# Layer 1's first shift and scale are multiplied in layer 0's routing, and one more half matrix is loaded ahead in each layer

## The edit

Pair 3's four chunks leave the list that is loaded and multiplied in the input projection of layer 0. They are loaded at the output projection, into places where four of the six matrices of experts 0 and 1 were loaded then, and multiplied by TensorE in the routing (two chunks before the prefix sums, two behind them), with a stationary matrix of 2 columns. Their sums are turned at the last expert. Expert 0's up and down and expert 1's gate and up are loaded once the chunk in their place is multiplied. The convolution's and the gMLP's buffers become one of 1 MB: in layer 0 it takes the first half of expert 3's up, in layer 1 the second half of expert 5's. For that, layer 0's last gates (two broadcasts of 512 KB) and the final gain (one) are loaded behind the experts. The diff, cut to its core:

```diff
@@ -149,6 +149,8 @@
+    DEFERRED = 3
+    PAIRS = (0, 1, 2, 4, 5, 3)
...
@@ -176,8 +178,8 @@
-        ybuf = sb("conv_y", [P, D])
-        vbuf = sb("gmlp_v", [P, D])
+        yvbuf = sb("conv_y_gmlp_v", [P, 2 * D])
+        ybuf, vbuf = yvbuf[:, 0:D], yvbuf[:, D:2 * D]
...
@@ -227,7 +229,11 @@
-            if l + 1 == DEPTH and isinstance(e, int) and e == 2 + RING and k1 <= HK:
+            if l + 1 == DEPTH and isinstance(e, int) and e == 2 + RING and k0 >= HK:
+                return yvbuf[:, :].rearrange("p (k f) -> p k f", k=HK)[:, k0 - HK:k1 - HK, :]
+            if l == 0 and isinstance(e, int) and e == RING and k1 <= HK:
+                return yvbuf[:, :].rearrange("p (k f) -> p k f", k=HK)[:, k0:k1, :]
+            if l + 1 == DEPTH and isinstance(e, int) and e == 2 + RING:
...
@@ -331,6 +337,8 @@
+            if m // 4 == DEFERRED:
+                a = (SLOT, 4096, 8192, SLOT + 4096)[m % 4]
...
@@ -407,7 +415,9 @@
-        g2q = ybuf[:, 0:Q]
+        sct_kept = modt[:, DEPTH - 1, 0, :, :]
+        deferred_sums = [qkbuf[:, a:a + Q] for a in (Q, 3328)]
+        g2q = wst[:, 0:2, :].rearrange("p h q -> p (h q)")
...
@@ -600,7 +610,7 @@
-        CHUNK_JOBS = {0: 4, 1: 5, 2: 6, 3: 7, 6: 8, 8: 9, 10: 10, 11: 11, 12: 12, 13: 13, 14: 14, 15: 15}
+        CHUNK_JOBS = {1: 4, 2: 5, 3: 6, 4: 7, 6: 8, 8: 9, 10: 10, 11: 11}
...
@@ -616,10 +626,14 @@
-            return 4 * (pair + 1) if pair < SUMMED[0] else 4 * SUMMED[0] + pair - SUMMED[0] + 1
+            return {0: 4, 1: 8, 2: 12, 4: 13, 5: 14, DEFERRED: 18}[pair]
...
-            return pb[pair if pair == 0 else 4 + pair % 2]
+            return pb[{0: 0, 1: 5, 2: 4, 4: 5, 5: 4, DEFERRED: 3}[pair]]
+
+        def copied_at(pair):
+
+            return PAIRS.index(pair) + 1
...
@@ -791,7 +806,7 @@
-            for m in (4, 16, 5, 6, 7, 17, "v", 8, 9, "c", 18, 10, 11, "z", 12, 19, 13, "u", 14, 15, "b"):
+            for m in (4, 16, 5, 6, 7, 17, "v", 8, 9, "c", 18, 10, 11, "z", 19, "u", "b"):
...
@@ -827,9 +842,11 @@
                 sp.dma_start(router_rows(l)[NT[l] * KD:(NT[l] + 1) * KD, :], norm2_g[l].rearrange("(k p) -> k p", p=P)).then_inc(s_rc.sem, 16)
-                load_expert(l, 1, l + 1, GATE)
                 if l == 0:
+                    load_mod(4 * DEFERRED)
                     load_mod(4 * LATE + 3)
+                else:
+                    load_expert(l, 1, l + 1, GATE)
                 early = GATE if l + 1 == DEPTH else ()
...
@@ -838,10 +855,12 @@
                 if l == 0:
-                    sp.wait_ge(s_modpe, pe_steps(NP - 1))
+                    sp.wait_ge(s_modpe, pe_steps(LATE))
                     sp.wait_ge(s_acc, 4 * len(SUMMED))
-                    load_expert(l, 0, l, UP + DOWN)
-                load_expert(l, 1, l + 1, UP)
+                    for part in range(1, 4):
+                        load_mod(4 * DEFERRED + part)
+                else:
+                    load_expert(l, 1, l + 1, UP)
                 sp.wait_ge(s_op.sem, s_op.at(l, 2 * NT[l]))
...
@@ -852,6 +871,12 @@
                     load_expert(l, 2, l + 2, UP)
+                    sp.wait_ge(s_modpe, pe_steps(LATE) + 1)
+                    load_expert(l, 0, l, UP)
+                    sp.wait_ge(s_modpe, pe_steps(LATE) + 2)
+                    load_expert(l, 0, l, DOWN)
+                    sp.wait_ge(s_modpe, pe_steps(DEFERRED))
+                    load_expert(l, 1, l + 1, GATE + UP)
                     sp.wait_ge(s_h2.sem, s_h2.at(l, NX))
...
@@ -861,14 +886,12 @@
                 sp.wait_ge(s_h2.sem, s_h2.at(l, NT[l]))
-                if l + 1 < DEPTH:
-                    for s in range(NT[l] // 2):
-                        sp.dma_start(vbuf[:, :] if s == 0 else ybuf[:, :], mod_part(l, s, 5)).then_inc(s_g2.sem, 16)
-                else:
+                if l + 1 == DEPTH:
                     for j in range(AHEAD):
...
                                      mod_d[l, 0, 5 * D + j * Q:5 * D + (j + 1) * Q].partition_broadcast(SLOTS)).then_inc(s_g2q, 16)
-                    sp.dma_start(vbuf[:, :], final_g.partition_broadcast(P)).then_inc(s_fg, 16)
+                    sp.wait_ge(s_we[(l + 2) % RING][UP[1]], weights_at(l, (l + 2) % RING, 1))
+                    load_expert(l, 2 + RING, l + 2 + RING, UP[1:])
                 if not early:
...
@@ -887,7 +910,7 @@
-                        load_expert_looped(l, expert_at(RING + j) if j < 2 else RING + j, l + j, 2, first, GATE + UP[:1] if j == 2 else ())
+                        load_expert_looped(l, expert_at(RING + j) if j < 2 else RING + j, l + j, 2, first, GATE + UP if j == 2 else ())
...
@@ -895,12 +918,13 @@
+                    load_fourth(UP[:1])
                     sp.wait_ge(s_hd, 16 * NT[l])
...
                     sp.wait_ge(s_gu[l], first)
-                    load_fourth(UP)
+                    load_fourth(UP[1:])
                     sp.wait_ge(s_d[l], first)
...
@@ -916,6 +940,8 @@
                                      for i in range(3, 6)]
+                    for s in range(NT[l] // 2):
+                        sp.dma_start(vbuf[:, :] if s == 0 else ybuf[:, :], mod_part(l, s, 5)).then_inc(s_g2.sem, 16)
                     first = sp.value_load(tab[l][0:1, NE - 2:NE - 1], min_val=0, max_val=NTILE)
...
@@ -926,6 +952,8 @@
                     load_expert(l + 1, 2, l + 3, GATE[:1])
+                else:
+                    sp.dma_start(vbuf[:, :], final_g.partition_broadcast(P)).then_inc(s_fg, 16)
             for t in range(NX):
...
@@ -1306,6 +1336,11 @@
                 silu(0)
+                act.wait_ge(s_inv, 2)
+                act.wait_ge(s_modpe, pe_steps(DEFERRED))
+                for i in range(2):
+                    ins = nc.scalar.copy(deferred_sums[i], mod_bank(DEFERRED)[:, i * Q:(i + 1) * Q])
+                ins.then_inc(s_mh, 1)
                 for T in range(1, AHEAD):
...
@@ -1315,6 +1350,7 @@
+                copy_turned(DEFERRED)
...
@@ -1348,26 +1384,27 @@
-            def modulate(m):
+            def modulate(m, first=0, last=3):
...
-                if c == 0 and pair >= 2:
-                    pe.wait_ge(s_mh, pair - 1)
-                    pe.wait_ge(s_modtc, n_turned(pair - 1))
+                if c == 0 and pair == 2:
+                    pe.wait_ge(s_mh, copied_at(0))
+                    pe.wait_ge(s_modtc, 1)
...
-                        mm = pe.matmul(mod_bank(pair)[32 * j:32 * j + 32, :], sct[:, 2 * c + k, :], wmodbuf(m)[:, k, j * MH:(j + 1) * MH],
-                                       start=(c == 0 and k == 0), stop=(c == 3 and k == 1), tile_position=(0, 32 * j))
+                        rows, by = (32, sct[:, 2 * c + k, :]) if pair != DEFERRED else (2, sct_kept[:, :, 2 * c + k])
+                        mm = pe.matmul(mod_bank(pair)[32 * j:32 * j + rows, :], by, wmodbuf(m)[:, k, j * MH:(j + 1) * MH],
+                                       start=(c == first and k == 0), stop=(c == last and k == 1), tile_position=(0, 32 * j))
...
-                pe.wait_ge(s_mh, pair - 1)
-                pe.wait_ge(s_modtc, n_turned(pair - 1))
+                pe.wait_ge(s_mh, copied_at(pair) - 1)
+                pe.wait_ge(s_modtc, 1)
...
@@ -1682,6 +1720,10 @@
                 logits(NT[l] - 1)
+                if l == 0:
+                    pe.wait_ge(s_og.sem, s_og.at(l, 2 * NT[l]))
+                    modulate(4 * DEFERRED + 1, 1, 3)
+                    modulate(4 * DEFERRED + 2, 1, 3)
...
@@ -1700,6 +1742,9 @@
                 mm.then_inc(s_lg.sem, 1)
+                if l == 0:
+                    modulate(4 * DEFERRED, 1, 3)
+                    modulate(4 * DEFERRED + 3, 1, 3)
...
@@ -1842,6 +1887,7 @@
                     if e == NE - 1:
+                        turn_mod(DEFERRED)
                         spread_last_tiles()
...
@@ -1849,6 +1895,7 @@
                     later_tiles(lo, hi, l + e, e // RING + 1)
+                pe.wait_ge(s_modtc, 2)
                 add_late(0, range(NLAST - 1))
...
```

More of the change, by code:

```diff
@@ L632, in n_turned @@
         def n_turned(upto):
-            return sum(turned(n) for n in range(upto))
+            return sum(turned(n) for n in PAIRS[:upto])
         def n_stored(upto):
-            return sum(not turned(n) for n in range(upto))
+            return sum(not turned(n) for n in PAIRS[:upto])
         def evacuated(jobs, upto, eng):
@@ L708, in load_mod @@
                 else:
-                    if m >= FIRST:
+                    if FIRST <= m < 4 * DEFERRED:
                         sp.wait_ge(s_modpe, m - 4 + 1 if m < FIRST + 2 else m - 2 + 1)
@@ L767, in load_expert_looped @@
                         continue
-                    if i == min(part for part in range(6) if part not in there):
+                    if i == DOWN[0]:
+                        sp.wait_ge(s_d[l], first)
+                    elif i == GATE[0]:
                         sp.wait_ge(s_gu[l], first)
-                    elif i == 4:
-                        sp.wait_ge(s_d[l], first)
                     if UP[0] in there:
@@ L802, in _ @@
```

(25 more changed lines are left out.)

## What the kernel has to compute

```python
def modulation(cvec, w_mod, b_mod):
    m = (jax.nn.silu(cvec) @ w_mod + b_mod)[:, None, :]
    return jnp.split(m, 6, axis=-1)

def trunk_layer(...):
    sh1, sc1, g1, sh2, sc2, g2 = mod_x
    csh1, csc1, cg1, csh2, csc2, cg2 = mod_c
    hx = rms_norm(x, norm1_g) * (1 + sc1) + sh1
    hc = rms_norm(xc, norm1_g) * (1 + csc1) + csh1
    ux, vx, bx, cx, zx, qx, kx, vvx = jnp.split(hx @ w_in, SPLITS, axis=-1)
    ...   # gMLP, gated convolution, attention, then w_out
    x = x + g1 * mix_x
    h2x = rms_norm(x, norm2_g) * (1 + sc2) + sh2
    ...
    y = grouped_moe(tokens, router_w, router_b, w_gate, w_up, w_down)   # 16 experts, top 2
    x = x + g2 * y[:b_ * n].reshape(b_, n, d)
```

## Where the time went without the edit

| | us |
|---|---|
| median of 3 runs (lowest, highest) | 940.4 (939.74, 941.55) |
| the profiled execution's own time | 942.59 |
| its span | 940.0 |
| TensorE matmul busy (share of the span) | 825.8 (88%) |
| VectorE busy | 409.0 (44%) |
| chain that ended last: DMA / TensorE | 48% / 42% |
| moved in all | 312.37 MB, mean 332 GB/s |

### Its profile

How to read it: one execution, slowest core, us unless ns; L and a number is a source line. 1 busy time by engine, 2 the same in 40 slices (tenths; PEclk the granted TensorE clock), 3 DMA queues, 4 the chain that set the end, 5 groups by cost and what they waited for, 6 DMA issues and landing times.

```text
span 940.0 us, 22149 instructions
## 1 busy us (share of the span) xinstructions
PE 825.8 (88%) x8895; PEld 497.2 (53%) x8895; DVE 409.0 (44%) x908; ACT 158.5 (17%) x389; POOL 109.8 (12%) x188
## 2 busy tenths in 40 slices
PE   3799999989998799999987786999997999997664
PEld 2236634456444467776754553787643555553332
DVE  1223623566735543343332137445628555553132
ACT  2311001354022011111110012313412000000001
POOL 2300100400012112222110223000001000000000
PEclk9799999999998899999998896999998999997777
DMA  9999995990265989999999994757647999999994
GB/s 369 390 392 380 358 383 191 403 415 20 89 269 221 368 333 418 419 409 418 412 415 411 398 397 136 226 223 288 221 174 291 367 413 412 417 421 418 419 414 173
DMA packets 70440, 312.37 MB, mean 332 GB/s; under 512 B 8496, under 2 KB 26192, under 8 KB 39648
## 3 DMA queue, kind: packets, MB, share of 16 engines
q1 hardware_dynamic: 56544, 288.45, 77.1%
q0 software_dynamic: 6240, 17.65, 5.0%
q10 hardware_dynamic: 7584, 5.19, 1.7%
HBM read 297.56 MB, written 13.80 MB: 331 GB/s over the span
## 4 chain that ended last, share of the span: by engine, by line
DMA 48%; PE 42%; DVE 4%; ACT 2%; issue 2%; SPq 1%; DVEq 0%; POOL 0%; ACTq 0%; POOLq 0%
DMA weight_ring<-in_w_gate_dram 20%; DMA weight_ring<-in_w_down_dram 11%; DMA weight_ring<-in_w_up_dram 10%; PE bank2to L1591 9%; PE bank L1506 7%; PE bank2to L1503 5%; DMA weight_ring<-in_w_mod_dram 5%; PE bank L1503 4%; PE bank L1719 3%; PE bank2to L1506 2%; PE bank2to L1362 2%; PE bank L1540 2%; PE bank2to L1460 2%; PE bank L1557 1%; PE bank L1731 1%
## 5 line engine op out<-in xcount | busy, mean ns | idle before, releaser
L1719 PE MATMUL bank<-weight_ring,qk_tokens 128*32 128x256 f32 x3824 | 246.8, 401 | 47.3 <-DMA weight_ring<-in_w_up_dram 44.3
L1719 PEld LDWEIGHTS bank<-weight_ring,qk_tokens 128*32 128x32 f32 x3824 | 149.2, 114 | 125.7 <-issue 67.9
L1731 PE MATMUL bank<-weight_ring,qk_tokens 128*32 128x256 f32 x1984 | 123.3, 387 | 0.2 <-DMA weight_ring<-in_w_down_dram 0.2
L1731 PEld LDWEIGHTS bank<-weight_ring,qk_tokens 128*32 128x32 f32 x1984 | 74.2, 113 | 38.1 <-DVE qk_tokens L2437 4.6
L1591 PE MATMUL bank2to<-weight_ring 128*128 128x512 f32 x192 | 84.7, 596 | 0.0
L1283 ACT ACTIVATE qk_tokens<-bank 64x256 f32<-64x256 f32 x62 | 23.3, 376 | 353.7 <-PE bank L1719 353.7
L2404 DVE STREAM_TRANSPOSE qk_tokens<-qk_tokens 128x256 f32<-128x256 f32 x38 | 24.9, 654 | 129.1 <-PE bank L1719 124.5
L2412 DVE TENSOR_TENSOR qk_tokens<-qk_tokens,bank 64x256 f32<-64x256 f32 x62 | 26.2, 423 | 100.4 <-ACT qk_tokens L1283 99.1
L1506 PE MATMUL bank<-weight_ring 128*128 128x512 f32 (+1 forms) x192 | 64.3, 489 | 0.0
L952 POOL TENSOR_SCALAR row_stats<-row_stats 128x1 f32<-128x1 f32 x22 | 5.2, 234 | 503.8 <-ACT weight_ring L1342 206.2
L2437 DVE STREAM_TRANSPOSE qk_tokens<-qk_tokens 64x128 f32<-64x128 f32 x124 | 51.3, 413 | 28.9 <-PE bank L1731 27.2
(11 more groups left out here) (328 smaller groups left out, 858.6 us busy)
## 6 DMA issues: line engine op xcount, KB each, us to landing
weight_ring<-in_w_down_dram SPq DMA_DIRECT2D x64, 1024.0 KB, 7.6
weight_ring<-in_w_up_dram SPq DMA_DIRECT2D x63, 1024.0 KB, 7.8
weight_ring<-in_w_gate_dram SPq DMA_DIRECT2D x60, 1024.0 KB, 7.9
weight_ring<-in_w_mod_dram SPq DMA_DIRECT2D x23, 2048.0 KB, 9.9
weight_ring<-in_w_in_dram SPq DMA_DIRECT2D x12, 1024.0 KB, 9.0
weight_ring<-in_w_out_dram SPq DMA_DIRECT2D x4, 2048.0 KB, 11.8
y_by_expert<-modulation_sums POOLq DMA_DIRECT2D x10, 512.0 KB, 12.1
y_by_expert<-qk_tokens ACTq DMA_DIRECT2D x158, 32.0 KB, 5.4
```

What stands on the lines that cost most here:

```text
L1719: mm = pe.matmul(gate_bank(l)[32 * g:32 * g + 32, 0:Q].rearrange("p (c f) -> p c f", c=2), hTe[:, k * SLOTS:(k + 1) * SLOTS], w.rearrange( ...
L1731: mm = pe.matmul(down_bank(l)[32 * g:32 * g + 32, 0:Q], aTe[:, k * SLOTS:(k + 1) * SLOTS], wdown(n)[:, k, g * Q:(g + 1) * Q], start=(k == ...
```

## On the chip

Slower: a run takes 0.78% more time than it did.

The changed kernel takes 951.4 us (median of 4 runs, 945.7 to 955.3), the kernel before beside it 941.0 us (4 runs, 939.7 to 946.1). The ratio is 1.0078, with a 95% interval of 1.0041 to 1.0115: it is slower. The profiled execution is the fastest of the four, 945.7 us with a span of 943.9 us, so its trace shows 3.9 us of the loss against the span of 940.0 us before.

A forecast was written before the change was run, and what follows sets the result against it. TensorE was taken to bound layer 0's input projection, saturated transfers the expert stages, with transfers mostly idle during the output projection. Layer 0's +5.3 us less about 3 us in layer 1 gave +2.3 us: 942.7 us, from 935 to 948 us.

The forecast's parts named there:

- The main cause: Layer 0's expert stage: 8.39 MB of expert weights loaded after the routing cost 20.2 us of its transfers.
- layer 1's gain of 3 us: Layer 1's expert stage: half matrix ahead (2.5 us) and final gain moved behind the loads (1.3 us) give back about 3 us.
- Layer 0's sum: Layer 0 as a whole: -7.4 + 20.2 - 5 - 2.5 = +5.3 us.
- The gain of the input projection: Layer 0's input projection: four chunks of 1.85 us leave the path, 7.4 us less.
- The price of the 8 MB after the idle transfers: Layer 0 behind the routing: 20.2 us for the moved weights, less 5 us of idle transfers from 293 to 350 us.
- The 2.5 us for the gate rows: Layer 0: 1.05 MB of gate rows move behind the last expert and give back 2.5 us.
- the first term: Layer 0's input projection: 4 x 1.85 = 7.4 us taken from the path.
- The final gain's move: Layer 1: 0.5 MB moved behind the loads, counted as 1.3 us.
- The multiplications in the routing: Layer 0's routing: the new multiplications fall into TensorE's wait for the routing and cost nothing.

The follow-up runs named there:

- second comparison: The changed kernel once more, nothing edited, against the kernel before: 949.05 us (7 runs) against 943.33 us, ratio 1.0048.
- the second part of the change alone: Half matrix ahead in each layer, gates and final gain behind the experts, pair 3 left as in the kernel before: 943.82 us, ratio 1.0010.

## Review

### Why the prediction was wrong

**The main cause was forecast, and it is the measured one.** The prediction said that 8.39 MB of expert weights move out of a gap into a saturated stage, at 20.2 us, and that the shorter input projection and the idle transfers don't pay for it. That is why the changed kernel is slower. With the loads of pair 3's 8 MB left out (so layer 1's true first shift and scale too), the expert weights back in the gap and the multiplications in place, the kernel took 931.5 us against 949.1 us, and the stretch between the starts of the two output projections fell from 461.7 us to 446.0 us, about what it is in the kernel before (446.4 us). The move of pair 3 alone, without the second part of the change, made the kernel slower by 0.72% (0.42 to 1.03).

**The direction was right, the size was not.** The forecast was 942.7 us, 2.3 us above the kernel before, with a range up to 948 us. The median was 951.4 us, by a ratio of 1.0078 (1.0041 to 1.0115); in a second comparison it was 949.1 us at 1.0048 (1.0017 to 1.0079), which is 4.5 us of 943.3. With the gain that it counted in layer 1 put at nothing, the prediction's own sum gives +5.3 us, 945.7 us. That step covers the miss of the second comparison (5.7 us by the medians); of the 10.5 us of the first (7.3 us by the ratio) it leaves 2 to 5 us that no trace shows.

**Layer 0's sum held by luck, as two of its terms missed in opposite directions.** The prediction had +5.3 us for layer 0; in the two traces of the changed kernel layer 1's output projection starts 4.6 and 4.5 us later than before. The gain of the input projection was put at four chunks, 7.4 us, but the first output projection starts 10.75 us earlier, and 12.35 us in the second trace. The price of the 8 MB after the idle transfers was put at 20.2 - 5 = 15.2 us; it measured 15.7 and 17.2 us, which is near. The 2.5 us for the gate rows that moved behind the last expert weren't seen: the two output projections start 462.7 us apart when pair 3 is moved and the gate rows are left where they were, and 461.7 and 463.2 us when both are moved. The difference in the first term is mostly waiting. The prediction read the input projection as one stretch in which TensorE sets the pace, but in the kernel before the chain runs through loads of chunks until 57.48 us:

```profile
45.50 11.94 DMA weight_ring<-in_w_mod_dram
57.48 1.92 PE bank2to L1362 x16
```

The changed kernel asks for chunk 4 one projection job later. TensorE's waits for chunks behind the first projection job, which starts at 32.84 us before and at 32.91 us after, were, before:

```profile
PE bank2to L1362 <- DMA weight_ring<-in_w_mod_dram: 3.9, 2, 2.2
```

and after:

```profile
PE bank2to L1399 <- DMA weight_ring<-in_w_mod_dram: 1.1, 2, 0.9
```

That is 2.8 us less of the 3.35 us that the term was short (3.1 us in the second trace, where it was short by 4.95). That the order of the chunks takes the waits away is read from the traces; no run isolates it.

**The step that failed is layer 1's gain of 3 us.** The prediction took 2.7 us of idle transfers at the start of layer 1's expert stage (2.5 us by the full share of 1.01 in the rows that it names) and let an extra half matrix (2.5 us) and the final gain (1.3 us), moved behind the loads, give back about 3 us. From its output projection to the end, layer 1 took 260.8, 262.6, 267.2 and 262.7 us in four traces with the half matrix ahead (two of the changed kernel), and 261.5, 263.1 and 261.2 us in three without it: no gain can be seen. The half matrix and the moved gates and final gain alone, without the move of pair 3, made the kernel neither faster nor slower, by a ratio of 1.0010 (0.9982 to 1.0038); the prediction had counted 5.5 us for them in both layers together, which lies outside this interval.

What the half matrix brought it lost again some 30 us later. At the start of the stage it filled the idle transfers only in part: over 36 us they ran at 357 to 371 GB/s in the four traces with it, and at 349 GB/s with it alone undone, which is 0.3 to 0.8 MB more of its 1.05 MB. The wait of SyncE's queue for the order of the experts, 3.5 us before, was 0.2 us in one of these traces but 1.5 to 3.5 us in the others. And the half matrix leaves expert 5 only two halves to load in the stream. There the queue waited 4.1 us at one time for a landed half, where it waited 2.1 us at most before, and the transfers fell to 287 GB/s for 2 us, in a stage that runs at 411. With the half matrix loaded in the stream again, as in the kernel before, the dip was gone (422 GB/s), and the 38 us around it ran at 421 GB/s against 398 and 393 in the two traces of the changed kernel, which is 0.9 to 1.1 MB. With expert 5's halves issued one part sooner the dip was gone too, and two others came (223 and 279 GB/s), one while the queue waited for TensorE to free a place; layer 1 then took 262.7 us. So the stretch has little slack of its own: an idle time that was filled in it came back at the next place where the queue has to wait.

**The final gain's move was worth nothing where it was counted.** In the kernel before, the queue issued it at 725.5 us, in the stretch with idle transfers in front of the wait for the order of the experts, so taking it out of there freed no saturated time. This is read from the trace; no run isolates it.

**The multiplications in the routing cost nothing that can be seen, as forecast.** They are busy for 8.9 us between 286 and 300 us. The kernel without the 8 MB has them too, and its output projections start 446.0 us apart, against 446.4 us in the kernel before and 444.8 us with the second part of the change alone.

**What stays open.** The profiled executions of the changed kernel lie 3.9 and 5.6 us above the span before, the medians of the two comparisons 10.5 and 5.7 us above theirs. Single executions of one kernel differ by up to 9.6 us in a comparison (945.7 to 955.3 changed, 939.2 to 948.0 before). No run here shows what the slowest executions lose in addition. Nor does one move the order of the expert loads without the bytes, though the transfers behind the routing run at 415 or 416 GB/s with and without them.

### What to carry to other kernels

A transfer stage that is saturated to its end is priced in bytes: what was displaced from the gap before it cost here its time at the stage's rate (20.2 us) less what idle transfers were left (15.7 to 17.2 us remained), however well the work that displaced it fitted in. Before weights are moved ahead into an idle stretch, ask what the queue waits for at the next place, a landed part, a result of the routing or a freed buffer: if that wait is next in line, the filled time can come back there. Read a wait for a load together with the place in the program of the instruction that asks for it: with the chunks asked for one job later, 2.8 us of waiting were gone that weren't in the count of instructions.

### What the runs showed of the hardware

The stream of 1 MB halves held 415 to 417 GB/s over 150 us and more in the kernel before and in layer 0 of the changed one, where the queue kept issuing. It fell to between 223 and 287 GB/s, over 2 to 4 us, where the queue's next issue came late, and to 78 GB/s over 4 us where it waited 3.9 us for a result of the routing. The Trainium skill (DMA: Bandwidth & Descriptors, Bandwidth) has 425 GB/s for a 16 MB load by one core alone. The 416 GB/s of the expert stage are 2% below that figure, so by it the stage had little left to gain in rate.
